# A Fourier mixing by its symmetry: 256 table columns in place of 512, mirrored tokens by a sum and a reversed difference

## The chip, the cores and the metric

The kernel runs on one core of one Trainium2 chip. Its time is the device time of one execution in microseconds (us). All values are 32-bit floats.

## What is computed

The program is two transformer blocks. The first has one layer (retention, a long convolution, a mixture of 32 experts). The second has two layers, and it runs on 256 tokens of 1,024 features, `x`, and on 256 context tokens, `ctx`. In the second block one quarter of the features of each layer goes through a Fourier mixing:

```
def fourier_mix(a):
    a4 = a.astype(jnp.float32).reshape(bsz, n, N_HEADS, GROUP_W // N_HEADS)   # 256 tokens, 4 heads of 64 channels
    f = jnp.fft.fft2(a4, axes=(1, 3), norm="ortho").real
    return f.reshape(bsz, n, GROUP_W).astype(a.dtype)
```

It is a transform over the 256 tokens and over the 64 channels of each head, of which the real part is kept. With C and S the cosine and sine tables of a transform, the real part is C(channels) C(tokens) minus S(channels) S(tokens). In the output token t, the first part takes the same value for t and for 256 - t, and the second part changes its sign. The other three quarters are a neighbourhood attention, a spatial gating and a differential attention. The four quarters together, 1,024 features, are multiplied by `w_out`, and the result is added to `x`. A feed-forward follows. The context goes through the same in layer 0 alone.

## The kernel before

**Layout.** Features lie on the 128 partitions, tokens along the free dimension. The quarter of the Fourier mixing is two tiles (j = 0, 1) of 128 features and 256 tokens. A 32-bit product of TensorE is two instructions in the trace, each with a weight load, so four products are eight instructions.

**The mixing takes three places**: once for the context, and once in each layer for the latent tokens. Each has four steps.
- The token transform (`L1588` for the context, `L2734` in `token_transform`): for each j, two products over the halves of the tokens, with 512 columns of the table `token_dft`. The first 256 columns are the cosines, the others the sines. The result fills a PSUM bank (4 and 5 for the context, 0 and 1 for the layers).
- The copy to SBUF (`L1723`; `spectrum`, `L3156`): VectorE, one instruction of 512 columns for each j.
- The channel transform (`L1596`; `channel_transform`, `L2743`): for each j, two products of 256 columns with the table `channel_dft`, one with the cosines and one with the negative sines. They add up in PSUM, in the same two banks.
- The copy to `yT` (`L1689`, `L3048`): ScalarE, 256 columns for each j. It raises the semaphore `four`.

**What sets the order.** Each engine runs its own list of instructions, written out by hand, and semaphores join the lists. The weights come through a ring of ten 1 MB slots in SBUF. SyncE issues their loads in a fixed order (`load_ahead`, `L282`), each as soon as the products on the slot's former contents are done.

**The context's mixing** stands inside the expert stage. There TensorE alternates between products of the experts (`L2015`, `L2037`) and of the context (`ctx_pe`, its products in `ctx_tile`, `L1546`). The token transform is in step (1, 3), the channel transform in step (2, 3). The products of the tiles 16 and 17 (step (3, 0) and (3, 1)) write to the banks 4 and 5, so they wait for `four`. VectorE has nothing of the context to do in step (2, 3) (`ctx_dve`); its next instruction there is the copy of an expert's output (`L2464`).

**In a layer** TensorE first does the products with `w_in` (`in_tile`), among them the attention's scores (`L2687`). The last steps of the attention, 12 units of it, stand behind the last of these products. I call this stretch the layer's tail. TensorE's order in it is: in layer 0 the transposes of a unit (`L2718`, into the banks 6 and 7), the token transform, a product of the attention with the values (`L2706`, written to bank 3), the transposes of two more units, then `heads_norm` (`L2763`), `gating_units` (`L2755`), the channel transform, the last product of the attention (`L2706`), and the products with `w_out` (`out_products`, `L2782`, 128 instructions). In layer 1 all transposes are done ahead of the token transform. Each pair of transposes is copied out of the banks 6 and 7 by ScalarE (`L2992`, semaphore `pt`), and the next transposes and the products with the values wait for it. `gating_units` waits for `ln`, which VectorE raises at the end of `normed` (`L3148` to `L3151`). `normed` in turn waits for a square root by ScalarE (`deviation`, `L2998`), and in both layers it stands behind the two copies of the spectrum in VectorE's list. Behind `gated` (`L3165`, `L3166`), VectorE goes on with two reciprocals and two products (`L3334`, `L3335`), which raise `post`.

`out_products` goes over the first four output tiles in three rounds: the feature tiles 0, 1, 4 and 5 (behind `four` and `gated`), then 2 and 3 (behind `y`), then 6 and 7 (behind `post`).

Of the kernel before, what the change touches and what calls it, by code (L numbers as in the profile page):

```python
# [13 lines left out]
ALU = mybir.AluOpType  # L14
# [3 lines left out]
P = 128  # L18
D = 1024
DT = D // P  # L20
T = 256
TT = T // P
EPS = 1e-6
GRID_W = 64

# [42 lines left out]
CONST2 = [("swap", 128), ("cos", T), ("sin", T), ("token_dft", 1024),  # L68
# [11 lines left out]
def build(nc, a, out):  # L80

    ctx = ExitStack()
    with ctx:
# [1380 lines left out]
        with ExitStack() as b2:  # L1464
# [97 lines left out]

            def ctx_pe(pe, g, i):
# [5 lines left out]
                if g < CTX_IN + 4:  # L1569
                    n = 4 * (g + 1) + i  # L1570
                    if n < OUT_TILE:
# [4 lines left out]
                        if n in (16, 17):  # L1576
                            pe.wait_ge(K("four"), n - 15)
# [6 lines left out]
                    if g == 1 and i == 3:  # L1584
                        pe.wait_ge(K("evac_s"), 10)
                        for j in range(2):
                            for t in range(TT):
                                mm = pe.matmul(bank[4 + j][:, :], aT_c[:, t, j * P:(j + 1) * P],  # L1588
                                               C2("token_dft", t * 512, 512), start=t == 0, stop=t == 1)
                            mm.then_inc(K("tdft"), 1)  # L1590
                    if g == 2 and i == 3:
                        pe.wait_ge(K("spec"), 2)
                        pe.wait_ge(K("evac_s"), 14)
                        for j in range(2):
                            for q in range(2):
                                mm = pe.matmul(bank[4 + j][:, 0:T], C2("channel_dft", q * P, P),  # L1596
                                               spec_c[:, j, q * T:(q + 1) * T], start=q == 0, stop=q == 1)
                            mm.then_inc(K("cdft"), 1)
# [9 lines left out]
                elif 0 <= 4 * g + i - CTX_OUT < DT:  # L1608
                    n = 4 * g + i - CTX_OUT
                    w = chunk_tile(c, GW)  # L1610
                    if n == 0:
                        pe.wait_ge(K("four"), 2)
# [39 lines left out]
            def ctx_act(act, g, i):  # L1652

                if g < CTX_IN + 4:
# [31 lines left out]
                    if g == 2 and i == 3:  # L1686
                        for j in range(2):
                            act.wait_ge(K("cdft"), j + 1)
                            nc.scalar.copy(yT_c[:, j, :], bank[4 + j][:, 0:T]).then_inc(K("four"), 1)  # L1689
# [16 lines left out]
            def ctx_dve(dve, g, i):  # L1706
# [13 lines left out]
                elif g == 1 and i == 3:  # L1720
                    for j in range(2):
                        dve.wait_ge(K("tdft"), j + 1)
                        nc.vector.tensor_copy(spec_c[:, j, :], bank[4 + j][:, :]).then_inc(K("spec"), 1)  # L1723
# [8 lines left out]
                elif g == 2 and i == 2:  # L1732
# [6 lines left out]
                    tt(sv_c, sv_c, over_rows("ln_b"), ALU.add).then_inc(K("ln"), 1)  # L1739
                elif g == 3 and i >= 2:  # L1740
# [891 lines left out]
            with stage() as block:  # L2632
# [5 lines left out]
                def _(pe):  # L2638
# [90 lines left out]
                    def token_transform(l):  # L2729

                        pe.wait_ge(S("in_out"), IN_BEFORE[l] + len(TILES[l]))
                        for j in range(2):
                            for t in range(TT):
                                mm = pe.matmul(bank[j][:, :], aT[:, t, j * P:(j + 1) * P], C2("token_dft", t * 512, 512),  # L2734
# [3 lines left out]
                    def channel_transform(l):  # L2738

                        for j in range(2):  # L2740
                            pe.wait_ge(S("spec"), 2 * l + j + 1)
                            for q in range(2):
                                mm = pe.matmul(bank[j][:, 0:T], C2("channel_dft", q * P, P), spec[:, j, q * T:(q + 1) * T],  # L2743
                                               start=q == 0, stop=q == 1)
# [792 lines left out]
```

## Time and profile before

| | |
|---|---|
| three runs, us | 1708.40, 1710.29, 1719.87; median 1710.29 |
| profiled execution | span 1708.7 us, first to last instruction; the profile gives no other time of it |
| TensorE (PE) busy | 1648.6 us, 96% of the span |
| its weight loads (PEld) | 1225.0 us, 72% |
| VectorE (DVE) busy | 850.8 us, 50% |
| ScalarE (ACT) busy | 348.1 us, 20% |
| read from HBM | 472.91 MB, mean 277 GB/s over the span |

PE's busy time holds time in which a product waits inside the engine, so 96% does not mean that it works at its peak. The context's mixing lies at 452 to 483 us, the tail of layer 0 at 1101 to 1117 us, and that of layer 1 at 1452 to 1466 us.

### The profile page before, as it was taken

The numbers are of one execution on the slowest core, as the hardware profiler recorded it, in microseconds if no ns is written. First come the engines' busy times: TensorE is split into PE (matmuls) and PEld (weight loads), VectorE is DVE, ScalarE is ACT, GpSimd is POOL, SyncE is SP. The second block draws the span as 40 slices with busy tenths as digits, with TensorE's granted clock in tenths as the row PEclk, the third lists the DMA queues.
The fourth block names the chain that finished last, engine by engine and source line by source line (L and its number), as shares of the span: only waits on it lengthen the run. The fifth ranks groups of instructions, "written<-read, shape, count | busy, mean of one in ns | idle before, by whom it ended". The sixth has DMA issues, their size and how long they took to land. (4 is left out here: it accounts for less than half of the span.)

```text
span 1708.7 us, 22809 instructions
## 1 busy us (share of the span) xinstructions
PE 1648.6 (96%) x9519; PEld 1225.0 (72%) x9519; DVE 850.8 (50%) x1757; ACT 348.1 (20%) x750; POOL 0.2 (0%) x4
## 2 busy tenths in 40 slices
PE   5999999999999999999999999999999999999997
PEld 4688887887754666766667667689955687799653
DVE  5499887774134220111011045647887445477755
ACT  4210113123224121000000033522200135122100
POOL 0000000000000000000000000000000000000000
PEclk9999999999998999999999999999999999999998
DMA  9655998576999999999999994233677221227610
GB/s 374 289 219 203 380 374 326 210 289 258 420 384 374 422 421 421 421 421 421 422 421 421 421 406 166 75 103 144 248 295 294 100 100 73 99 100 303 231 57 25
DMA packets 62672, 475.45 MB, mean 278 GB/s; under 512 B 7816, under 2 KB 11305, under 8 KB 12905
## 3 DMA queue, kind: packets, MB, share of 16 engines
q1 hardware_dynamic: 61336, 472.70, 68.5%
q8 instruction: 76, 1.25, 0.3%
q10 hardware_dynamic: 1232, 1.28, 0.3%
q14 instruction: 28, 0.22, 0.0%
HBM read 472.91 MB, written 1.05 MB: 277 GB/s over the span
## 5 line engine op out<-in xcount | busy, mean ns | idle before, releaser
L1546 PE MATMUL bank<-hT,ring 128*128 128x256 f32 x704 | 159.0, 382 | 5.6 <-issue 2.8
L1546 PEld LDWEIGHTS bank<-hT,ring 128*128 128x128 f32 x704 | 131.7, 190 | 39.5 <-issue 13.7
L761 PE MATMUL bank<-hT,ring 128*128 128x256 f32 x704 | 152.9, 379 | 0.0
L761 PEld LDWEIGHTS bank<-hT,ring 128*128 128x128 f32 x704 | 133.7, 190 | 19.4 <-issue 1.0
L2015 PE MATMUL bank<-ring,rowsT 128*32 128x512 f32 x1008 | 118.4, 602 | 0.3 <-DMA ring<-in_expert_w 0.3
L2820 PE MATMUL bank<-ring,second_work 128*128 128x512 f32 x192 | 97.2, 593 | 0.6 <-DVE tmp L3206 0.6
L1546 PE MATMUL bank<-tmp,ring 128*128 128x256 f32 x384 | 86.5, 382 | 1.6 <-DMA ring<-in_w_ff 1.0
L1546 PEld LDWEIGHTS bank<-tmp,ring 128*128 128x128 f32 x384 | 71.9, 190 | 20.2 <-issue 7.5
L2661 PE MATMUL bank<-hT,ring 128*128 128x256 f32 x320 | 73.5, 386 | 3.5 <-ACT dfk L2962 3.1
L2015 PEld LDWEIGHTS bank<-ring,rowsT 128*32 128x32 f32 x1008 | 28.4, 110 | 64.4 <-issue 62.0
L653 DVE SCALAR_TENSOR_TENSOR ring<-ring,tmp 128x1024 f32<-128x1024 f32 x60 | 71.3, 1221 | 2.7 <-DMA ring<-in_ada_wT 2.5
L2661 PEld LDWEIGHTS bank<-hT,ring 128*128 128x128 f32 x320 | 61.0, 194 | 13.1 <-issue 5.0
L2659 PE MATMUL bank<-ring,hT 128*128 128x256 f32 x288 | 65.1, 379 | 0.0
L2820 PEld LDWEIGHTS bank<-ring,second_work 128*128 128x128 f32 x192 | 36.2, 190 | 34.0 <-issue 32.3
L2843 PE MATMUL bank<-cT,tmp 128*128 128x128 f32 x448 | 59.4, 275 | 0.8 <-DVE tmp L3234 0.8
L2037 PE MATMUL bank<-ring,moe_hidden 128*32 128x512 f32 x512 | 58.9, 596 | 1.1 <-DMA ring<-in_expert_w 1.1
L2659 PEld LDWEIGHTS bank<-ring,hT 128*128 128x128 f32 x288 | 53.7, 190 | 8.4 <-issue 1.0
L1546 PE MATMUL bank<-ctx_work,ring 128*128 128x256 f32 x256 | 57.8, 382 | 1.4 <-DMA ring<-in_w_ff 1.4
L1546 PEld LDWEIGHTS bank<-ctx_work,ring 128*128 128x128 f32 x256 | 47.9, 190 | 13.5 <-issue 5.0
L1762 DVE SCALAR_TENSOR_TENSOR cT<-bank,mod,cT 128x256 f32<-128x256 f32 x8 | 3.9, 484 | 107.7 <-PE bank L1546 107.7
L2782 PE MATMUL bank<-tmp,ring 128*128 128x256 f32 x256 | 55.8, 380 | 0.0
L2843 PEld LDWEIGHTS bank<-cT,tmp 128*128 128x128 f32 x448 | 54.5, 192 | 1.2 <-DVE tmp L3234 1.2
(574 smaller groups left out, 2607.5 us busy)
## 6 DMA issues: line engine op xcount, KB each, us to landing
ring<-in_expert_w SPq DMA_DIRECT2D x190, 1024.0 KB, 15.7
ring<-in_w_ff SPq DMA_DIRECT2D x64, 1024.0 KB, 11.7
ring<-in_ada_wT SPq DMA_DIRECT2D x22, 2048.0 KB, 10.4
ring<-in_w_ff_pairs SPq DMA_DIRECT2D x32, 1024.0 KB, 8.9
ring<-in_w_in SPq DMA_DIRECT2D x29, 1024.0 KB, 8.9
ring<-in_w_in SPq DMA_DIRECT2D x13, 2048.0 KB, 9.8
ring<-in_ada_w SPq DMA_DIRECT2D x11, 2048.0 KB, 14.3
ring<-in_w_out SPq DMA_DIRECT2D x12, 1024.0 KB, 7.1
```

Source lines behind the costliest of these rows:

```text
L653: nc.vector.scalar_tensor_tensor(out=w if m == len(conds) - 1 else products_out, in0=w, scalar=1.0, in1=cond_rows[conds[m]], op0=ALU.mult, ...
L761: mm = pe.matmul(dst, w, x, start=k == 0, stop=k == len(products) - 1)
L1546: mm = pe.matmul(ctx_bank(i)[:, 0:T], w, x, start=part == n == 0, stop=part == parts - 1 and n == len(products) - 1)
L1762: nc.vector.scalar_tensor_tensor(out=cT[:, n, :], in0=ctx_bank(FF2_TILE + n)[:, 0:T], scalar=mods[1][:, 40 + n, 1:2], in1=cT[:, n, :], op0 ...
L2015: mm = pe.matmul(up[m][x * CAP:(x + 1) * CAP, :], rowsT[:, 2 * n + k, x * CAP:(x + 1) * CAP], w[:, x, :], start=n == k == 0, stop=n == 3 a ...
L2037: mm = pe.matmul(up[1 - half_d][x * CAP:(x + 1) * CAP, :], hidT[:, h, x * CAP:(x + 1) * CAP], w[:, x, :], start=h == 0, stop=h == HT - 1)
L2659: mm = pe.matmul(dst, x[:, t], w[:, k, :], start=k == 0, stop=k == DT - 1)
L2661: mm = pe.matmul(dst, w[:, k, t], x, start=k == 0, stop=k == DT - 1)
L2782: mm = pe.matmul(out_bank(n), w[:, k, (n % 2) * P:(n % 2 + 1) * P], yT[:, k, :], start=k == 0, stop=k == DT - 1)
L2820: return pe.matmul(bank[SEVEN_BANK[name]][:, :], a_side, b_side, start=j == 0, stop=j == PAIRS - 1)
L2843: mm = pe.matmul(up_bank(p, UP_AT[n]), q[w][:, k, :], q[x][:, k, :], start=k == 0, stop=k == 3)
```

## The change

FOLD is 128. `token_dft` becomes 256 columns: the cosines of the tokens 0 to 128 (129 columns) and the sines of the tokens 1 to 127. So the token transform has 256 columns, its copy has 256 columns, and the whole table c2 is 256 KB smaller. The channel transform no longer adds up: the cosines are multiplied with the first 129 columns and the negative sines with the other 127, each into its own columns. For both j they now go to one bank, bank 4 for the context and bank 6 in the layers, so in the layers the channel transform waits for all of the attention's copies out of bank 6 (`pt`). ScalarE copies the 129 even columns of both j in one instruction (semaphore `even`). Then VectorE makes the rest, in two instructions of 2 x 127 columns (`mirrored`): the tokens 255 down to 129 as even minus odd, written in reversed order, and then the tokens 1 to 127 as even plus odd. It raises `four` once. In the layers it does this between `gated` and the reciprocals. `out_products` takes the feature tiles 4 and 5 first and waits for `four` only then. In the layers `token_transform`, `spectrum` and ScalarE's copy change in the same way as the context's, which the diff below shows.

```
-CONST2 = [("swap", 128), ("cos", T), ("sin", T), ("token_dft", 1024),
+CONST2 = [("swap", 128), ("cos", T), ("sin", T), ("token_dft", 2 * T),
...
+            def folded(b):
+                return b[:, :].rearrange("p (j t) -> p j t", j=2)
+
+            def channel_products(pe, dst, s):
+                pe.matmul(dst[:, 0:FOLD + 1], C2("channel_dft", 0, P), s[:, 0:FOLD + 1], start=True, stop=True)
+                return pe.matmul(dst[:, FOLD + 1:T], C2("channel_dft", P, P), s[:, FOLD + 1:T], start=True, stop=True)
+
+            def mirrored(dve, y, parts):
+                odd = parts[:, :, FOLD + 1:T]
+                all_of(dve, nc.vector.tensor_tensor(y[:, :, T - 1:FOLD:-1], y[:, :, 1:FOLD], odd, ALU.subtract))
+                return nc.vector.tensor_tensor(y[:, :, 1:FOLD], y[:, :, 1:FOLD], odd, ALU.add)
...
 @@ ctx_pe @@
-                        if n in (16, 17):
-                            pe.wait_ge(K("four"), n - 15)
+                        if n == 16:
+                            pe.wait_ge(K("four"), 1)
...
-                                mm = pe.matmul(bank[4 + j][:, :], aT_c[:, t, j * P:(j + 1) * P],
-                                               C2("token_dft", t * 512, 512), start=t == 0, stop=t == 1)
+                                mm = pe.matmul(bank[4 + j][:, 0:T], aT_c[:, t, j * P:(j + 1) * P],
+                                               C2("token_dft", t * T, T), start=t == 0, stop=t == 1)
...
-                            for q in range(2):
-                                mm = pe.matmul(bank[4 + j][:, 0:T], C2("channel_dft", q * P, P),
-                                               spec_c[:, j, q * T:(q + 1) * T], start=q == 0, stop=q == 1)
-                            mm.then_inc(K("cdft"), 1)
+                            mm = channel_products(pe, folded(bank[4])[:, j, :], spec_c[:, j, 0:T])
+                        mm.then_inc(K("cdft"), 1)
...
 @@ ctx_act and ctx_dve @@
-                        for j in range(2):
-                            act.wait_ge(K("cdft"), j + 1)
-                            nc.scalar.copy(yT_c[:, j, :], bank[4 + j][:, 0:T]).then_inc(K("four"), 1)
+                        act.wait_ge(K("cdft"), 1)
+                        nc.scalar.copy(yT_c[:, 0:2, 0:FOLD + 1], folded(bank[4])[:, :, 0:FOLD + 1])\
+                            .then_inc(K("even"), 1)
...
-                        nc.vector.tensor_copy(spec_c[:, j, :], bank[4 + j][:, :]).then_inc(K("spec"), 1)
+                        nc.vector.tensor_copy(spec_c[:, j, 0:T], bank[4 + j][:, 0:T]).then_inc(K("spec"), 1)
...
+                elif g == 2 and i == 3:
+                    dve.wait_ge(K("even"), 1)
+                    mirrored(dve, yT_c[:, 0:2, :], folded(bank[4])).then_inc(K("four"), 1)
...
 @@ channel_transform @@
                         for j in range(2):
                             pe.wait_ge(S("spec"), 2 * l + j + 1)
...
+                            if j == 0:
+                                pe.wait_ge(S("pt"), TURNS * (l + 1))
+                            mm = channel_products(pe, folded(bank[6])[:, j, :], spec[:, j, 0:T])
+                        mm.then_inc(S("cdft"), 1)
...
 @@ out_products @@
+                        FIRST_K = (4, 0)
...
-                                               start=k == 0, stop=k == DT - 1)
+                                               start=k == FIRST_K[n >= 4], stop=k == DT - 1)
...
-                        pe.wait_ge(S("four"), 2 * (l + 1))
                         pe.wait_ge(S("gated"), 2 * (l + 1))
                         for n in range(4):
-                            some(n, (0, 1, 4, 5))
+                            some(n, (4, 5))
+                        pe.wait_ge(S("four"), l + 1)
+                        for n in range(4):
+                            some(n, (0, 1))
...
 @@ VectorE, once for each layer @@
                         gated(l)
+                        dve.wait_ge(S("even"), l + 1)
+                        mirrored(dve, yT[:, 0:2, :], folded(bank[6])).then_inc(S("four"), 1)
                         dve.wait_ge(S("droot"), l + 1)
...
-        "token_dft": tile(np.concatenate([np.cos(a1), np.sin(a1)], 1)),
+        "token_dft": tile(np.concatenate([np.cos(a1)[:, 0:FOLD + 1], np.sin(a1)[:, 1:FOLD]], 1)),
```

## Rows read from the trace of the kernel before

**Rows 1.** The page: the span, and the DMA share in forty slices of 42.7 us.
```profile
span 1708.7 us, 22809 instructions
...
DMA  9655998576999999999999994233677221227610
```

**Rows 2.** The chain of waits, layer 0's tail: start us, length us, engine, tile, line, count.
```profile
1102.58 3.44 PE bank L2734 x8
1106.01 1.88 PE bank L2706 x16
...
1112.68 1.93 PE bank L2743 x8
...
1116.48 27.82 PE bank L2782 x128
```

**Rows 3.** The same chain in layer 0's feed-forward: products of 257 and of 128 columns.
```profile
1147.34 8.28 PE bank L2866 x38
...
1161.25 73.53 PE bank L2843 x656
```

**Rows 4.** Instructions in order of time, layer 0's tail: start us, length us; idle before, releaser.
```profile
1103.96 1.07 ACT L2992 COPY second_work<-bank 128x512 f32<-128x512 f32 x2
...
1108.52 1.07 ACT L2992 COPY second_work<-bank 128x512 f32<-128x512 f32 x2 [0.21 <-PE bank L2718]
...
1109.73 1.06 PE L2718 MATMUL bank<-base,second_work 128*128 128x128 f32 x8 [0.82 <-ACT second_work L2992]
...
1110.40 1.07 ACT L2992 COPY second_work<-bank 128x512 f32<-128x512 f32 x2 [0.81 <-PE bank L2718]
...
1113.78 0.37 ACT L3048 COPY tmp<-bank 128x256 f32<-128x256 f32 x1 [1.39 <-PE bank L2743]
1113.96 1.75 DVE L3334 RECIPROCAL second_work<-second_work 128x256 f32<-128x256 f32 x1
```

**Rows 5.** Instructions in order of time, layer 1's tail.
```profile
1455.75 0.30 ACT L2998 ACTIVATE lnst<-lnst,eps 128x2 f32<-128x2 f32 x1
...
1457.24 0.69 DVE L3156 COPY tmp<-bank 128x512 f32<-128x512 f32 x1 [1.02 <-PE bank L2734]
1457.85 0.15 DVE L3148 RECIPROCAL lnst<-lnst 128x2 f32<-128x2 f32 x1
...
1460.23 1.09 PE L2755 MATMUL bank<-sgu_w,second_work 128*64 128x128 f32 x16 [2.17 <-DVE second_work L3151]
...
1462.26 0.43 DVE L3166 TENSOR_TENSOR tmp<-second_work 128x256 f32<-128x256 f32 x1
```

**Rows 6.** Groups by line and shape, VectorE: a sum of SBUF and PSUM; busy us, mean ns.
```profile
L3242 DVE TENSOR_TENSOR second_work<-tmp,bank 128x256 f32<-128x256 f32 x28 | 11.7, 418 | 0.8 <-ACT tmp L3068 0.8
```

**Rows 7.** Instructions in order of time, the context's transform beside the experts.
```profile
452.25 3.60 PE L1588 MATMUL bank<-c,ctx_work 128*128 128x512 f32 x8
...
481.04 1.89 PE L1596 MATMUL bank<-tmp,c 128*128 128x256 f32 x8
...
486.43 3.72 PE L1546 MATMUL bank<-ring,hT 128*128 128x256 f32 x16
...
486.57 0.69 DVE L2464 COPY yb<-bank 128x512 f32<-128x512 f32 x1 [13.06 <-PE bank L2037]
```

**Rows 8.** Windows: busy us of PE, PEld, DVE, ACT, POOL; clock; DMA share; GB/s.
```profile
513.00:516.00 3.00, 1.33 (x12) 0.30 (x4) 1.43 (x5) 2.96 (x7) 0.00 (x0) 1.00 1.01 415
...
519.00:522.00 3.00, 3.00 (x14) 1.17 (x12) 1.73 (x5) 0.00 (x0) 0.00 (x0) 0.50 1.01 421
...
540.00:545.00 5.00, 5.00 (x43) 2.53 (x41) 0.69 (x1) 0.98 (x3) 0.00 (x0) 0.96 0.33 84
...
1455.00:1460.00 5.00, 3.06 (x8) 1.03 (x6) 3.35 (x6) 1.72 (x3) 0.00 (x0) 1.00 0.40 170
```

**Rows 9.** Waits from 440 to 546 us, DMA queue and PE: us, times, longest.
```profile
SPq L282 <- PE bank L1546: 36.8, 5, 8.6
...
PE bank L2025 <- DVE moe_hidden L2454: 2.0, 1, 2.0
```

More of the change, by code:

```diff
@@ L24 @@
 GRID_W = 64
+FOLD = T // 2
 HEADS = 4
@@ L1611, in ctx_pe @@
                     if n == 0:
-                        pe.wait_ge(K("four"), 2)
+                        pe.wait_ge(K("four"), 1)
                         pe.wait_ge(K("y"), 4)
@@ L2733, in token_transform @@
                             for t in range(TT):
-                                mm = pe.matmul(bank[j][:, :], aT[:, t, j * P:(j + 1) * P], C2("token_dft", t * 512, 512),
+                                mm = pe.matmul(bank[j][:, 0:T], aT[:, t, j * P:(j + 1) * P], C2("token_dft", t * T, T),
                                                start=t == 0, stop=t == 1)
@@ L2741, in channel_transform @@
                             pe.wait_ge(S("spec"), 2 * l + j + 1)
-                            for q in range(2):
-                                mm = pe.matmul(bank[j][:, 0:T], C2("channel_dft", q * P, P), spec[:, j, q * T:(q + 1) * T],
-                                               start=q == 0, stop=q == 1)
-                            mm.then_inc(S("cdft"), 1)
+                            if j == 0:
+                                pe.wait_ge(S("pt"), TURNS * (l + 1))
+                            mm = channel_products(pe, folded(bank[6])[:, j, :], spec[:, j, 0:T])
+                        mm.then_inc(S("cdft"), 1)
                     def gating_units(l):
@@ L3045, in _ @@
                                                      bias=eps[:, 0:1]).then_inc(S("droot"), 1)
-                                for j in range(2):
-                                    act.wait_ge(S("cdft"), 2 * l + j + 1)
-                                    nc.scalar.copy(yT[:, j, :], bank[j][:, 0:T]).then_inc(S("four"), 1)
+                                act.wait_ge(S("cdft"), l + 1)
+                                nc.scalar.copy(yT[:, 0:2, 0:FOLD + 1], folded(bank[6])[:, :, 0:FOLD + 1])\
+                                    .then_inc(S("even"), 1)
                             attend(l, s)
@@ L3155, in spectrum @@
                         dve.wait_ge(S("tdft"), 2 * l + j + 1)
-                        nc.vector.tensor_copy(spec[:, j, :], bank[j][:, :]).then_inc(S("spec"), 1)
+                        nc.vector.tensor_copy(spec[:, j, 0:T], bank[j][:, 0:T]).then_inc(S("spec"), 1)
                     def gated(l):
```

## The prediction

> **What bounds the kernel now.** I went first through the page's slices [rows 1]: from the eleventh slice to the twenty-fourth (427 to 1025 us) the DMA share stands at its top digit, and in the layers behind it far lower. So the context's mixing, at 452 to 483 us, lies in a stage that loads may bound, and the two mixings of the layers lie where they don't. Next I read the chain of waits in the tail of layer 0 [rows 2]: it stays on TensorE, through the token transform, the channel transform and the products with `w_out`, which begin just as the last product of the attention ends. What is taken from TensorE there can move the end, if nothing else is late. The instructions in order of time say what else is late. In layer 0 the product with the values and each new set of transposes stand right behind ScalarE's copies of the transposed scores [rows 4]; in layer 1 TensorE waits 2.17 us at `gating_units` for VectorE's `normed`, which begins only after the second copy of the spectrum [rows 5]. Last I read the windows and waits of the expert stage [rows 8, 9].
>
> **What a product costs.** From the chain: eight instructions of 512 columns take 3.44 us, 0.430 each; 128 of 256 columns take 27.82 us, 0.217 each [rows 2]; 656 of 128 columns take 73.53 us, 0.112 each, weight loads included [rows 3]. So a token transform loses 8 x (0.430 - 0.217) = 1.70 us of TensorE and a channel transform 8 x (0.217 - 0.112) = 0.84 us. The new channel products have 129 and 127 columns. The nearest rows are those of 128 columns below (0.112) and 256 above (0.217), and a run of 257 columns at 8.28 / 38 = 0.218 says that an odd count costs nothing visible [rows 3]. I take 0.112. No row shows an output that begins on an odd column; at the upper bound the channel transform gains nothing, which is 3 x 0.84 = 2.5 us less in all.
>
> A page of the Trainium skill speaks against this edit: "PSUM — Partial Sum Buffer", section Specifications (TRN2), says that PSUM is reached in 8-byte lines and that a pattern with gaps slows matmuls; 127 columns without gaps that begin on column 129 start in the middle of such a line. By that rule, stretched to this case, the sum would be that of the upper bound.
>
> **Layer 0.** The token transform would end at 1102.58 + 8 x 0.217 = 1104.32 instead of 1106.01. The product behind it needs ScalarE's copies, which end at 1103.96 + 1.07 = 1105.03 and do not move; TensorE follows such a copy by 0.14 us (1108.52 + 1.07 to 1109.73) [rows 4]. It starts at 1105.17: of the 1.70 us, 0.84 remains. What follows up to the channel transform hangs on TensorE and moves with it. The new wait for `pt`: the last copies end at 1111.47 [rows 4], so 1110.63 with the shift, and the channel transform comes to its place at 1112.68 - 0.84 = 1111.84. The wait is covered by 1.2 us, in which TensorE does `heads_norm` and `gating_units`. With 0.84 us off the channel transform, the products with `w_out` begin 1.68 us earlier, at 1114.80.
>
> Is `four` there in time? The channel transform ends at 1111.84 + 0.90 = 1112.74. One copy by ScalarE (0.37, the 256-column row [rows 4]; 258 columns here), two sums by VectorE (0.42 each, 256 columns from SBUF and PSUM [rows 6]) and three handovers of 0.14 give 1114.4. It is asked for after the first round, 16 instructions or 3.5 us past 1114.80, at 1118.3. No row shows a reversed write. From below it costs the 0.42 of the plain sum; from above I take the slowest row of VectorE on 256 columns, the reciprocal at 1.75 [rows 4]. Two at 1.75 put `four` at 1117.1, still in time, so either price is hidden under the round over the tiles 4 and 5. Were that cover gone, the 1.6 us from channel transform to `four` would stand in the open, less the 1.88 us of the attention's last product. Behind the wait for `even` VectorE holds the two reciprocals and products that raise `post`: they start at 1114.4 instead of 1113.1 and need 2 x 1.75 and two products at about 0.42, some 4.3 us; `post` is asked for after three rounds, 10.4 us past 1114.80. The wait that was moved within `out_products` gains nothing by itself, since these products did not wait before.
>
> **Layer 1.** The second copy of the spectrum starts 1.70 us earlier, at 1455.54, and with 256 columns takes about 0.42 [rows 6] in place of 0.69 us. That ends at 1455.96; what is late next is ScalarE's square root, which ends at 1456.05 [rows 5] and doesn't move. `normed` begins at 1456.08 in place of 1457.85, 1.77 us earlier, and TensorE's wait before `gating_units` keeps its length and moves by as much. With the channel transform: 1.77 + 0.84 = 2.61 us. `gated` ends at 1462.69 - 1.77 = 1460.9 [rows 5], ahead of the products with `w_out` at 1465.1 - 2.6 = 1462.5.
>
> **The context.** TensorE saves 1.70 us at 452 and 0.84 at 481 us, 2.54 in all. `four` is ready at 481.04 - 1.70 + 0.90 + 1.6 = 481.9 and tile 16 asks for it at 486.43 - 2.54 = 483.9 [rows 7]. VectorE was idle for 13.06 us there [rows 7], so the two new sums delay nothing. Does the saving reach the end? Up to 546 us TensorE waits for no load at all, while the DMA queue waits for TensorE to free slots, 36.8 us on one line alone [rows 9], and the DMA share falls to 0.33 at 540 to 545 us [rows 8]. The ring runs dry because TensorE is late. An earlier TensorE frees the slots earlier, the loads restart earlier, and from there they run without a gap to the stage's end [rows 1]. So I take the full 2.54 us; the bounds are 0 and 2.54. The 256 KB less of tables are worth 0.6 us at 415 GB/s, but they lie ahead of the place where the ring runs dry, so I take nothing.
>
> **Sum.** 2.54 + 1.68 + 2.61 = 6.8 us. The profiled span of 1708.7 us becomes 1701.9. The span stands 1.6 us below the median of the runs, 1710.3, so the time is 1703.5 us, 0.4% less.
>
> **The rivals.**
> - *The context's saving is hidden by the loads.* For it: 421 us long the DMA share is at its top. Against it: the gap at 540 us [rows 8]. Saving 1.68 + 2.61 = 4.3 us: 1706.0.
> - *The odd-column products cost what long ones cost* (the skill's rule above). For it: no row shows such an output. Against it: 257 columns cost no more than 256. Saving 6.8 - 2.5 = 4.3: 1706.0.
> - *More than the sum.* After the attention beside the experts left TensorE only 1.33 us busy in 3, its granted clock went from 1.00 to 0.50, its lower level of 1.2 GHz, for all of 519 to 522 us, with shares of it at either side [rows 8]. Work that comes earlier may miss part of this stretch; two such stretches at half clock are worth about 1.5 us each, 3 in all: 1700.5.
> - *Slower: the emptier tails lose the clock.* TensorE has less to do in the tails. In layer 1 it is already busy for only 3.06 us of 5, at a clock of 1.00 [rows 8]. If the clock fell to 1.2 GHz there and stayed so through one round of `out_products`, 27.82 us of work would take twice as long: 1703.5 + 27.8 = 1731 at worst, and 1717 if it stayed for half of it. It decides from 6.8 us of lost work on. Against it: the wait in layer 1 keeps its length, and in layer 0 the new gap is 0.85 us.
>
> **How the numbers follow.** The forecast has a chance of 0.55, the hidden context 0.18, the dear odd columns 0.08, more than the sum 0.11, the slower case 0.05; 0.03 are left for what I don't see. The range from 1699 to 1711 us takes in the first four and the scatter of a median. It leaves out the slow case and a run like the highest of before, 1719.9. The runs of before lie 0.7% apart, and about 1% is what a measurement of this kernel can tell from no change. Faster by over 1% would be under 1693, 17 us: two and a half times the sum, chance 0.03. Slower by over 1% is the far end of the clock's rival: 0.03. Within 1%: 0.94.
>
> **What would show it.** In the profile after: token transforms of eight instructions in 1.74 us and channel transforms in 0.90; in layer 0 a gap of about 0.85 us between token transform and the product with the values, ended by ScalarE `L2992`; in layer 1 `normed` released by the square root, and `gating_units` about 2.9 us after the token transform's end; no wait of `out_products` for `four`; the gap in the DMA at 540 us earlier by 2.5 us, and the second block's start with it. I am wrong if TensorE waits for `mirrored`, if the channel products keep 0.217, or if the layers begin at the same time as before.

## The result

The changed kernel takes 1700.37 us (median of 8 runs, 1698.16 to 1705.24); the kernel before took 1710.63 us in 8 runs beside them. The ratio is 0.9931, 95% interval 0.9912 to 0.9951: 10.3 us less by the medians, 0.7%. I forecast 1703.5 in a range of 1699 to 1711, that is 6.8 us less. The time lies in the range, near its lower end, and within 1%; but the gain is half as large again as the sum. The rival "more than the sum" had 1700.5 and a chance of 0.11.

The profiled execution, in the lines that answer to [rows 1] (the span; the DMA share in forty slices):

```profile
span 1703.3 us, 22811 instructions
...
DMA  9755997576999999999999994233577222227610
```

Its span is 5.4 us shorter. It was the slowest of its eight runs (1705.24, 1.9 us more than its span), so this one trace shows less than the medians. The loads' share keeps its shape.

**The context**, TensorE and VectorE in order of time (start us, length us), beside [rows 7]:

```profile
452.16 1.89 PE L1603 MATMUL bank<-c,ctx_work 128*128 128x256 f32 x8
...
479.25 0.39 PE L1569 MATMUL bank<-tmp,c 128*128 128x129 f32 x2
479.47 0.39 PE L1570 MATMUL bank<-tmp,c 128*128 128x127 f32 x2
...
480.75 0.42 DVE L1575 TENSOR_TENSOR tmp<-tmp,bank 128x254 f32<-128x254 f32 x1 [9.03 <-ACT tmp L1701]
481.20 0.42 DVE L1576 TENSOR_TENSOR tmp<-tmp,bank 128x254 f32<-128x254 f32 x1
...
483.80 3.72 PE L1547 MATMUL bank<-ring,hT 128*128 128x256 f32 x16
```

The token transform takes 1.89 us instead of 3.60. The starts of the channel products lie 0.22 us apart for two instructions, 0.11 each, whether 129 or 127 columns and whether the output begins on an odd column. The reversed difference costs the 0.42 us of the plain sum. Tile 16 starts 2.63 us earlier, where 2.54 were forecast. The gap in the DMA at 540 us was to come 2.5 us earlier; instead it all but closes, with a DMA share of 0.91 where [rows 8] has 0.33:

```profile
540.00:545.00 5.00, 5.00 (x48) 1.49 (x44) 0.00 (x0) 1.00 (x2) 0.00 (x0) 1.00 0.91 338
```

**The tail of layer 0**, beside [rows 2, 4]:

```profile
1098.43 1.89 PE L2750 MATMUL bank<-c,second_work 128*128 128x256 f32 x8
1101.09 1.95 PE L2722 MATMUL bank<-second_work,nav 128*64 128x256 f32 x16 [0.77 <-ACT second_work L3011]
...
1107.76 0.49 PE L1569 MATMUL bank<-tmp,c 128*128 128x129 f32 x2
...
1108.96 0.38 ACT L3066 COPY tmp<-bank 128x258 f32<-128x258 f32 x1 [1.42 <-PE bank L1570]
...
1109.82 0.42 DVE L1576 TENSOR_TENSOR tmp<-tmp,bank 128x254 f32<-128x254 f32 x1
...
1110.73 5.45 PE L2799 MATMUL bank<-tmp,ring 128*128 128x256 f32 x24
```

As forecast: a gap of 0.77 us ended by ScalarE's copy, and `four` ready at 1109.82 + 0.42 = 1110.24, before the products with `w_out` even start. The tail as a whole got 1.70 us shorter (1.68 forecast).

**The tail of layer 1**, beside [rows 5]:

```profile
1450.24 1.89 PE L2750 MATMUL bank<-c,second_work 128*128 128x256 f32 x8
...
1452.39 0.29 ACT L3017 ACTIVATE lnst<-lnst,eps 128x2 f32<-128x2 f32 x1
1452.72 0.17 DVE L3167 RECIPROCAL lnst<-lnst 128x2 f32<-128x2 f32 x1
...
1455.11 1.72 PE L2771 MATMUL bank<-sgu_w,second_work 128*64 128x128 f32 x16 [2.12 <-DVE second_work L3170]
...
1457.35 0.64 PE L1570 MATMUL bank<-tmp,c 128*128 128x127 f32 x2
...
1460.66 7.61 PE L2799 MATMUL bank<-tmp,ring 128*128 128x256 f32 x34
```

`normed` is released by the square root, as forecast. But the gating products behind the wait take 1.72 us instead of 1.09, and the channel products 0.64 instead of 0.39. From the token transform's start to `w_out` it is 10.42 us, 1.04 less than before, where 2.61 were forecast. The windows show the clock (columns as in [rows 8]):

```profile
1449.00:1454.00 5.00, 3.99 (x21) 2.85 (x19) 2.06 (x5) 3.71 (x6) 0.00 (x0) 1.00 0.59 210
1454.00:1459.00 5.00, 3.89 (x26) 3.32 (x28) 2.63 (x6) 0.12 (x1) 0.00 (x0) 0.66 0.02 3
```

Behind the wait the granted clock was at its lower level, 1.2 GHz, for part of the second window. I call such a stretch a fall.

So the three terms of work are in place but for this fall, and by the medians more than their sum arrived. **Theory "the clock":** the rest is stretches at 1.2 GHz that the kernel before runs through and the changed one does not. **Rivals:** the work terms are worth more than I summed, or something else in the layers or the context gained. In the expectations "the sum" says that the saved work is all there is, and "something else" is the last of these rivals.

### The profile page after: what moved, and what is told of

It reads as the page before. It is cut to its first block and busy times, and to the rows that moved or that the text cites. A ratio compares the mean times of both kernels' runs of the same rounds, so it can differ in the third digit from the quotient of the medians.

```text
span 1703.3 us, 22811 instructions
## 1 busy us (share of the span) xinstructions
PE 1641.3 (96%) x9519; PEld 1224.9 (72%) x9519; DVE 851.7 (50%) x1763; ACT 346.6 (20%) x747; POOL 0.2 (0%) x4
```

## The experiments

The kernel before ran again beside five groups of these kernels: 105 runs, mean 1711.4 us, mean granted clock 0.9918. Below, "less than before" is against this mean; behind each mean and difference stands its 95% interval, worked out from the scatter of the runs.

**e1 and e2: one part of the change alone.** The table stays at 1024 columns; the 256 wanted ones are read as 129 and 127:

```
+for at_d, at_s, width in ((0, 0, FOLD + 1), (FOLD + 1, T + 1, FOLD - 1)):
+    for t in range(TT):
+        mm = pe.matmul(bank[4 + j][:, at_d:at_d + width], aT_c[:, t, j * P:(j + 1) * P],
+                       C2("token_dft", t * 512 + at_s, width), start=t == 0, stop=t == 1)
```

> The kernel before with the change in the context's mixing alone; the layers keep their old transforms, and the table keeps its 1024 columns (the 256 wanted columns are read from it as 129 and 127). Theory 'the sum' (what TensorE saves is all there is): 2.5 us less than before, about 1708. Theory 'the clock in the context's attention' (work that comes earlier there misses part of the stretch at 1.2 GHz): the profiled pair lost 5.1 us to the lower clock between 514 and 541 us before and 1.7 us after, 3.4 less, so 2.5 + 3.4 = 5.9 us less, about 1705, and the lower clock in its trace lasts 4 us or less between 510 and 541 us. Theory 'hidden by the loads': no change.

> The kernel before with the change in the two layers' mixing alone. 'The sum': 1.7 + 2.6 = 4.3 us less than before, about 1706. 'The clock in the context's attention': also 4.3 at most, since nothing ahead of layer 0 moves, or 2.7 where the clock falls in the tail of layer 1 as it did in the profile of the change (1.7 + 1.0). A third theory, that the gain beyond the sum sits in the layers: 7 us or more.

Measured: e1 1706.5 ± 1.0 us (10 runs), 4.9 less than before, twice its 2.5 and nearer the 5.9 of "the clock". e2 1703.6 ± 1.8 (6 runs), 7.9 less, as the theory had it that puts the excess into the layers (7 or more). In the trace of e2 the tails got shorter by 1.70 and 2.60 us, so the work terms are the forecast ones to a tenth of a microsecond. Both parts gain more than their work, if e2's six runs can be trusted (see h4).

**e3 and e4: the clock held in the context.** Spare products into an idle bank in two waits of TensorE beside the context's attention; the second is a wait for the experts' hidden rows:

```
+    if s == 5:
+        pe.wait_ge(S("moe_silu"), 2)
+        for _ in range(4):
+            pe.matmul(bank[0][:, 0:T], ident, hT[:, 0, cs], start=True, stop=True)
     pe.wait_ge(K("pt"), u)
...
+    if q == 1:
+        for _ in range(4):
+            pe.matmul(up[0][:, 0:T], ident, hT[:, 0, cs], start=True, stop=True)
     pe.wait_ge(S("moe_hid"), q + 1)
```

> The kernel before with four spare products of 256 columns (1.7 us) in each of two waits of TensorE in the context's attention, 1.79 us at the transposes and 1.96 us before the turning of the hidden rows; they write a bank that is free there. 'The clock in the context's attention': without these idle stretches the clock stays up, and the 5.1 us that the lower clock cost between 514 and 541 us go: 3 to 5 us less than before. 'The sum': the clock there decides nothing about the end, no change (0 to 0.3 us more).

> The changed kernel with the same spare products in the same two waits. 'The clock in the context's attention': 1.7 us less than the changed kernel, and 6.8 us less than e3, which is the sum of the prediction. 'The sum': as the changed kernel, and 10 us less than e3.

Measured: e3 1708.2 ± 0.9 (12 runs), 3.3 ± 1.0 less than before, for work added. e4 1700.4 ± 2.8 (6 runs), where the changed kernel itself has 1701.0 (14 runs); whether it gained the 1.7 us of "the clock" these six runs don't tell. The two stand 7.8 ± 2.8 us apart, which is nearer 6.8 than 10 but takes in both. So e3 speaks against "the sum", by which nothing was to change, and the difference does not decide yet.

**f1 to f4: four waits filled.** f1 is the kernel before, f2 the changed one, f3 has the change in the layers alone, and f4 is the changed kernel with nothing added. To the products of e3 were added seven in the wait at the start of layer 1 and four ahead of the gating of layer 1:

```
     if first_x and l == 1:
+        if k == 0:
+            for _ in range(7):
+                pe.matmul(dst, ident, hT[:, 0, cs], start=True, stop=True)
         pe.wait_ge(S("h"), DT + k + 1)
...
-    pe.wait_ge(S("ln"), l + 1)
     pe.wait_ge(S("exp"), 2 * UNITS * (l + 1))
     pe.wait_ge(S("y"), 4 * l + 3)
+    if l == 1:
+        for _ in range(4):
+            pe.matmul(bank[3][:, 0:T], ident, hT[:, 0, cs], start=True, stop=True)
+    pe.wait_ge(S("ln"), l + 1)
```

> The kernel before with spare products in four waits of TensorE: the two of the context's attention (1.7 us each), the wait of 3.13 us for the normed rows at the start of layer 1 (seven products, 3.0 us) and that of 2.17 us ahead of the gating in layer 1 (1.7 us). Theory 'the clock' (each of these waits can be followed by a stretch at 1.2 GHz, and what the change gains beyond its sum is that fewer of them fall on it): 1.7 us more are gained than with two waits filled, so about 5.5 us less than before, and the granted clock of the run rises from 0.992 to 0.996. Theory 'something else in the layers': as with two waits filled, 3.8 us less than before.

> The changed kernel with the same spare products in the same four waits. 'The clock': 6.8 us less than f1, the sum of the prediction, since neither kernel has a stretch at 1.2 GHz left in these places; that is about 1699. 'Something else in the layers': 9 us or more less than f1.

> The change in the layers alone, with the same spare products in the same four waits. 'The clock': 4.3 us less than f1 and 2.5 us more than f2, the two terms of the prediction. 'Something else in the layers': 7 us or more less than f1, as e2 stood 8.4 us below the kernel before.

> The changed kernel again, beside the others on the same chip: 10 to 11 us less than the kernel before by both theories. 'The clock': its trace shows stretches at 1.2 GHz behind some of the four waits, not the same ones as the first profile (513, 1353 and 1455 us); 1 to 3 us more than f2.

Measured: f1 1710.6 ± 0.9, f2 1704.0 ± 2.3, f3 1707.6 ± 1.7, f4 1701.2 ± 1.7 (ratio to the kernel before 0.9942, 0.9925 to 0.9958). f4 and the first 8 runs make 14 of the changed kernel, mean 1701.0 ± 1.3. The levels miss: f1 gained 0.9 us, not 5.5, and f2 is 2.8 us slower than f4 where it was to be faster. The traces of f1 and f3 say why. TensorE in order of time at the start of layer 1, f1:

```profile
1356.05 3.26 PE L2665 MATMUL bank<-hT,base 128*128 128x256 f32 x14 [3.17 <-ACT dfk L2975]
1359.14 4.05 PE L2671 MATMUL bank<-hT,ring 128*128 128x256 f32 x18
```

and f3:

```profile
1355.59 6.11 PE L2680 MATMUL bank<-hT,base 128*128 128x256 f32 x14 [3.17 <-ACT dfk L2994]
```

The seven products stand behind the wait and not in it: TensorE waits for ScalarE's copy of a key tile (`dfk`), one instruction ahead of where I put them. They cost 3.1 us, and 6 at the lower clock. What f1, f2 and f3 still tell is their differences: f1 to f2 6.5 ± 2.4, as the sum has it (6.8), and f1 to f3 3.0 ± 1.8 (4.3 by "the clock", 7 or more by "something else"). f4, the changed kernel again, shows the tail of layer 1 without a fall:

```profile
1449.73 1.89 PE L2750 MATMUL bank<-c,second_work 128*128 128x256 f32 x8
...
1454.60 1.09 PE L2771 MATMUL bank<-sgu_w,second_work 128*64 128x128 f32 x16 [2.12 <-DVE second_work L3170]
...
1458.59 1.78 PE L2799 MATMUL bank<-tmp,ring 128*128 128x256 f32 x7
```

Same wait, 2.12 us; the gating takes 1.09 us, and from token transform to `w_out` it is 8.86 us, 2.60 less than before: the forecast term.

**g1 to g4: the same, with the seven products ahead of the right wait, for all four combinations.**

```
+    first_x = n == next(i for i, t in enumerate(TILES[l]) if t[0] == "x")
+    if first_x and l == 1:
+        for _ in range(7):
+            pe.matmul(bank[7][:, 0:T], ident, hT[:, 0, cs], start=True, stop=True)
     if n >= 2 and not (l == 1 and n in (4, 5)) ...:
         pe.wait_ge(S("in_out"), IN_BEFORE[l] + n - 1)
```

> As f1, the kernel before with spare products in four waits, but the seven products at the start of layer 1 now stand ahead of the wait of 3.13 us (in f1 they stood behind it and cost 3.1 us). 'The clock': f1 less 3.1 us, that is 1707; the granted clock of its runs is above that of the kernel before (0.992). 'Something else in the layers': as with two waits filled, 1708.

> The same four waits filled, with the change in the context alone. 'The clock': with the clock held, the context is worth its 2.5 us against g1, not the 5.2 us by which e1 stood below the kernel before. 'Something else': 5 us less than g1.

> The same four waits filled, with the change in the layers alone. 'The clock': 4.3 us less than g1, not the 7.8 us by which the mean of e2 stood below the mean of the kernel before. 'Something else in the layers': 7 us or more less than g1.

> The same four waits filled, with the whole change. 'The clock': 6.8 us less than g1, about 1700, and no more than 2 us from the changed kernel as it is. 'Something else': 10 us or more less than g1.

TensorE in g1 at the same place: the spare products fill the time and cost nothing.

```profile
1352.11 3.19 PE L2656 MATMUL bank<-hT,base 128*128 128x256 f32 x14
1355.35 5.02 PE L2672 MATMUL bank<-hT,ring 128*128 128x256 f32 x22
```

Measured: g1 1705.4 ± 1.8, g2 1703.4 ± 1.2, g3 1702.5 ± 2.1, g4 1700.4 ± 1.4. The kernel before gains 6.1 ± 1.8 us from having these four waits filled, with more work on TensorE; the changed kernel gains 0.6 ± 1.7, no more than its scatter. The four traces show no fall behind these waits. With them filled the context is worth 2.0 ± 1.9 us (2.5 forecast), the layers 2.9 ± 2.4 (4.3) and both 5.0 ± 2.0 (6.8). The 10 us of "something else" lie outside: nothing is gained beyond the work where the waits are filled.

**h1 to h4: which wait, and is e2 real?** h1 has only the products at the start of layer 1, h2 only those ahead of the gating, h3 both of these in e2's kernel, h4 is e2's kernel again.

> The kernel before with spare products in one wait alone, that of 3.13 us at the start of layer 1 (seven products, 3.0 us). 'The clock': two waits in the context are worth 3.2 us (the mean of e3 against that of the kernel before), all four 6.0 (g1), so the two in layer 1 are worth 2.8; as the profile of the kernel before shows a stretch at 1.2 GHz behind this one (1359 to 1363 us, 1.7 us lost) and none behind the other, 1.7 to 2.8 us less than before. 'Something else in the layers': no change.

> The kernel before with spare products only in the wait of 2.17 us ahead of the gating in layer 1 (four products, 1.7 us). 'The clock': 0 to 1.1 us less than before, what the start of layer 1 leaves of the 2.8. 'Something else in the layers': no change.

> The change in the layers alone, with spare products in the two waits of layer 1 and none in the context. 'The clock': e2 stood 7.8 us below the kernel before, 3.5 more than its sum of 4.3, because it already misses the stretches behind these two waits; filling them then gains nothing more: 1703.5, as e2. If it gains 2.8 us again (1700.8), the excess of e2 is not in these waits.

> The change in the layers alone, again: 'the clock' and 'something else' both 7.8 us less than the mean of the kernel before if e2 was no chance; if the excess of e2 was the scatter of six runs, 4.3 to 6 us. Its trace tells whether a stretch at 1.2 GHz lies at 1353 to 1363 us and at 1453 to 1460 us (e2 had none).

Measured: h1 1708.5 ± 2.5 (3.0 less than before), h2 1712.0 ± 1.2 (0.6 more), h3 1704.2 ± 1.9 (7.2 less), h4 1706.4 ± 2.2 (5.0 less). The start of layer 1 is worth 3.0 ± 2.5 us, the gating nothing (0.6 ± 1.3 more). h4 shows that e2's excess was in large part the scatter of six runs: e2 and h4 together, 18 runs, stand 6.0 ± 1.7 us below the kernel before, against 4.3 forecast. h3 came where "the clock" put it, but that expectation rested on e2's excess and has lost its ground.

h1 and h2 are the same program up to layer 1. TensorE in order of time in the context's attention, h1:

```profile
516.31 0.63 PE L1807 MATMUL bank<-base,ctx_work 128*128 128x128 f32 x4 [1.78 <-ACT ctx_work L1852]
516.87 1.06 PE L2015 MATMUL bank<-ring,rowsT 128*32 128x512 f32 x8
```

and h2:

```profile
516.39 0.63 PE L1807 MATMUL bank<-base,ctx_work 128*128 128x128 f32 x4 [1.79 <-ACT ctx_work L1852]
516.95 1.85 PE L2015 MATMUL bank<-ring,rowsT 128*32 128x512 f32 x8
```

The same wait to a hundredth; once the clock stays up behind it, once it falls and eight instructions take 1.85 us instead of 1.06. Whether it falls is not a property of the program alone. The Trainium skill, "TensorE: Matmul & The Clock Gate", section "What's actually happening", says that the gate does not start anew with a kernel, so that the place of a change varies between runs of the same kernel. These two traces fit that, with a fall behind the wait in one and none in the other; they do not show why.

Windows of 20 us over that attention, h2 (as the kernel before has it, compare the 0.50 in [rows 8]):

```profile
510.00:530.00 20.00, 18.21 (x112) 5.97 (x104) 10.08 (x31) 12.42 (x38) 0.00 (x0) 0.83 1.01 422
530.00:550.00 20.00, 17.93 (x136) 9.73 (x136) 6.35 (x17) 6.43 (x20) 0.00 (x0) 0.91 0.78 308
```

the changed kernel:

```profile
510.00:530.00 20.00, 17.94 (x117) 6.31 (x116) 10.99 (x32) 11.79 (x41) 0.00 (x0) 0.91 1.01 422
530.00:550.00 20.00, 17.99 (x130) 9.69 (x130) 6.49 (x16) 6.74 (x14) 0.00 (x0) 1.00 0.97 386
```

and g1, the kernel before with its waits filled:

```profile
510.00:530.00 20.00, 19.89 (x141) 8.18 (x143) 12.78 (x40) 13.53 (x41) 0.00 (x0) 1.00 1.01 422
530.00:550.00 20.00, 19.66 (x144) 10.24 (x136) 5.64 (x14) 8.13 (x20) 0.00 (x0) 1.00 1.01 420
```

The time lost to the lower clock is 20 us times what the clock lacks to 1.00: 3.4 + 1.8 = 5.2 us in h2, 1.8 in the changed kernel, nothing in g1. Over all traces with these waits open: with the old timing 5.2 (before), 3.4 (e2), 0 (h1), 5.2 (h2), 3.4 (h3), 5.2 (h4) and 0 (i2, below), mean 3.2; with the context's new timing 1.8 each time (after, e1, f4, i1). In g1 the DMA share at 530 to 550 us is full again, so the gap of [rows 8] goes as well.

**i1 and i2: what is left in the changed kernel, and the old timing put back.** Both are the changed kernel. i1 has the seven products at the start of layer 1 alone. i2 computes the context's two transforms twice over:

```
+for _ in range(2):
     for t in range(TT):
         mm = pe.matmul(bank[4 + j][:, 0:T], aT_c[:, t, j * P:(j + 1) * P], C2("token_dft", t * T, T), ...)
...
+for _ in range(2):
     mm = channel_products(pe, folded(bank[4])[:, j, :], spec_c[:, j, 0:T])
```

> The changed kernel with the seven spare products ahead of the wait at the start of layer 1 alone. That wait was worth 3.0 us in the kernel before (h1, by the means). The two traces of the changed kernel show a stretch at 1.2 GHz behind it, 3.4 and 1.7 us lost. 'The clock': 1.5 to 3 us less than the changed kernel's mean of 1701.0 if these traces are typical; 0.6 or less if they are not, since all four waits together gave the changed kernel 0.6 us (g4).

> The changed kernel with the context's two transforms computed twice over, so that TensorE gets back the 2.6 us that the change took from it there and the attention behind it begins as late as before, with all else as changed. 'The sum': 2.6 us more than the changed kernel's mean of 1701.0, 1703.6. 'The clock': also the longer stretches at 1.2 GHz behind the attention's waits come back (five of six traces with the old timing lost 3.3 to 5.2 us there, three with the new one 1.7 to 1.8), so 4 to 6 us more, 1705 to 1707. 'Hidden by the loads': no change.

Measured: i1 1700.5 ± 2.9 (5 runs), 0.5 ± 2.8 less than the changed kernel. That is the second branch of its expectation, that the two traces (3.4 and 1.8 us lost at 1350 to 1370 us) are not typical, but five runs don't exclude the first. They hardly can be typical: they are of the slowest of eight and the slowest of six runs, both at a mean clock of 0.992, and the 14 runs have 0.9943. i2 1706.5 ± 3.0 (11 runs), 5.4 ± 3.1 more than the changed kernel: within "the clock" (4 to 6), but the interval takes in the sum's 2.6. Its mean clock fell to 0.9914 from 0.9943. Its one trace, with a span of 1702.2 us below that mean, has no fall in the context; its falls lie behind the two waits of layer 1. So i2 leans to the theory and does not decide.

**All kernels in one account.** The work is what the forecast's terms give for each kernel (with -3.1 for the misplaced products of f1 to f3). The clock column is the mean granted clock of the runs less 0.9918, times 1705 us; it is an upper bound, since a low clock costs nothing where TensorE idles, and it is measured in the same runs as the time, so the table is an account and no forecast.

| kernel | runs | mean clock | work | clock | together | measured |
|---|---|---|---|---|---|---|
| changed (with f4) | 14 | 0.9943 | 6.8 | 4.3 | 11.1 | 10.4 |
| e1 context alone | 10 | 0.9932 | 2.5 | 2.5 | 5.0 | 4.9 |
| e2, h4 layers alone | 18 | 0.9932 | 4.3 | 2.4 | 6.7 | 6.0 |
| e3 before, 2 waits | 12 | 0.9936 | 0 | 3.1 | 3.1 | 3.3 |
| e4 changed, 2 waits | 6 | 0.9947 | 6.8 | 5.0 | 11.8 | 11.1 |
| f1 before | 12 | 0.9937 | -3.1 | 3.4 | 0.3 | 0.9 |
| f2 changed | 7 | 0.9941 | 3.7 | 4.1 | 7.8 | 7.4 |
| f3 layers | 12 | 0.9933 | 1.2 | 2.7 | 3.9 | 3.9 |
| g1 before, 4 waits | 6 | 0.9950 | 0 | 5.5 | 5.5 | 6.1 |
| g2 context, 4 waits | 5 | 0.9966 | 2.5 | 8.3 | 10.8 | 8.1 |
| g3 layers, 4 waits | 6 | 0.9943 | 4.3 | 4.4 | 8.7 | 9.0 |
| g4 changed, 4 waits | 5 | 0.9944 | 6.8 | 4.5 | 11.3 | 11.0 |
| h1 before, start | 12 | 0.9940 | 0 | 3.8 | 3.8 | 3.0 |
| h2 before, gating | 12 | 0.9912 | 0 | -0.9 | -0.9 | -0.6 |
| h3 layers, both | 10 | 0.9928 | 4.3 | 1.8 | 6.1 | 7.2 |
| i1 changed, start | 5 | 0.9936 | 6.8 | 3.2 | 10.0 | 10.9 |
| i2 context twice | 11 | 0.9914 | 4.2 | -0.7 | 3.5 | 5.0 |

Fifteen of the seventeen kernels come within 1.1 us, i2 within 1.5; g2 is out by 2.7. That so many come so close is in part luck, as the mean clock counts falls wherever they are. Among the 105 runs of the kernel before, time and clock go together at two thirds of the table's factor (1.1 us for 0.001). And the traces show falls that the change has nothing to do with: at 20 to 40 us up to 5 us are lost, yet in the traces without a fall near 410 us the context's token transform starts at 452.2 to 453.1 us whether 0, 1.8 or 3.4 are. No version is better than the change as it stands: g4, e4 and i1 are level with it.

**Stretch by stretch.** What no mean shows, the traces do. The profiled pair, cut at the first product of each stretch:

| stretch | before, us | changed, us | less | forecast | lost to falls, before and changed |
|---|---|---|---|---|---|
| to the context's token transform | 452.25 | 452.16 | 0.1 | 0 | |
| from it to layer 0's first product | 572.81 | 567.74 | 5.1 | 2.5 | 5.2, 1.8 in the attention |
| to layer 0's token transform | 77.35 | 78.53 | -1.2 | 0 | 0, 0 |
| layer 0's tail, to `w_out` | 14.00 | 12.30 | 1.7 | 1.7 | 0, 0 |
| to layer 1's token transform | 337.19 | 339.51 | -2.3 | 0 | 1.8, 3.4 |
| layer 1's tail, to `w_out` | 11.46 | 10.42 | 1.0 | 2.6 | 0, 1.8 |
| to the end | 243.65 | 242.64 | 1.0 | 0 | see below |
| sum | 1708.7 | 1703.3 | 5.4 | 6.8 | |

Layer 0's first product, its first scores, and the kernel's last products, in the kernel before:

```profile
1025.06 7.14 PE L2661 MATMUL bank<-hT,ring 128*128 128x256 f32 x32 [0.32 <-PEq L307]
...
1044.63 1.14 PE L2687 MATMUL bank<-dfk,second_work 32*128 32x512 f32 x8 [0.35 <-DVE dfk L3104]
...
1696.28 3.43 PE L2772 MATMUL bank<-tmp,ones 128*128 128x256 f32 x10 [2.32 <-DVE tmp L3306]
```

and in the changed one:

```profile
1019.90 7.14 PE L2677 MATMUL bank<-hT,ring 128*128 128x256 f32 x32 [0.32 <-PEq L308]
...
1040.65 1.14 PE L2703 MATMUL bank<-dfk,second_work 32*128 32x512 f32 x8 [1.52 <-DVE dfk L3123]
...
1691.89 2.43 PE L2788 MATMUL bank<-tmp,ones 128*128 128x256 f32 x10 [2.32 <-DVE tmp L3325]
```

The second stretch settles the context. With the old timing it takes 568.4 us in the six traces without a fall in the attention (e3, f1, f3, g3, h1, i2), 571.2 where 3.4 us are lost (e2, h3) and 572.7 where 5.2 are (before, h2, h4). With the new timing it takes 566.6 without a fall (e4, f2, g2) and 567.3 with 1.8 lost (after, e1, f4, i1). (g1 and g4 have a fall of their own at 990 us and are left out. A fall near 615 us, which the changed kernel has too, costs nothing visible: f1 and f3 without it take 568.7 and 568.6 us, g3, h1 and i2 with it 568.3 to 568.7.) So the saved work is worth 1.7 ± 0.7 us there, less than the forecast 2.5, and with the old timing a lost microsecond of clock costs about 0.8. With the waits open the means are 571.0 and 567.3, 3.7 us apart, of which some 2.0 go with the falls.

How the work's part arrives shows in the DMA share. At 465 to 480 us it is 0.88 to 0.95 in all twelve traces with the old timing, i2 among them, and 1.00 to 1.01 in all eight with the new. SyncE issues the loads behind the context's transform at 469.79 us instead of 471.59. The changed kernel, and i2, which does the transforms twice:

```profile
465.00:480.00 15.00, 15.00 (x104) 11.42 (x103) 2.84 (x5) 3.18 (x6) 0.00 (x0) 1.00 1.01 417
...
465.00:480.00 15.00, 15.00 (x102) 11.32 (x101) 2.83 (x5) 2.81 (x5) 0.00 (x0) 1.00 0.91 348
```

The head of layer 0 gives 1.2 us back: TensorE waits 1.52 us instead of 0.35 for VectorE, and VectorE for the load of the bias table (`in_rpb`, 8.6 us instead of 7.4). In the nine traces with the context's waits filled this stretch takes 76.9 us, in the others 76.9 to 78.7. So filled waits gain up to 1.8 us there too, where no fall lies. At the end the last products take 1.0 to 1.7 us longer where a fall reaches them, in four of the eight traces with the old layers and two of the twelve with the new.

## Why the prediction was right or wrong

- **What a product costs: right.** 129 and 127 columns cost 0.11 us each, an output on an odd column the same. The rule of the Trainium skill, "PSUM — Partial Sum Buffer", section Specifications (TRN2), that a pattern with gaps slows matmuls, does not reach to this case by these rows: an unbroken row that starts in the middle of a line was not slowed.
- **Layer 0: right.** 1.70 us against 1.68 in all twelve traces with the new layers, the gap behind the token transform (0.77 against 0.85), its releaser, and `four` without a wait.
- **Layer 1: right in work, wrong where the clock falls.** 2.59 to 2.60 us against 2.61 in eight traces; 0.98 to 1.04 in the four (after, e4, h4, i2) in which the clock fell around the gating, out of seven with that wait open; with the old layers it fell there in one of four (e3). In the first trace that cost 1.6 us. This is the rival "slower" at work, at 1.6 us in place of its 14 to 28: the wait at the gating kept its length, 2.12 us, and the fall was short.
- **The context: right on TensorE, right in kind on the path, too high at the end.** 2.63 us were there at 483 us, but at layer 0's first product 1.7 ± 0.7 of the work's 2.54 us are left. That an earlier TensorE frees slots earlier and closes a pause of the loads was right. But the pause was another: the one at 465 to 480 us, not the one at 540. The latter comes with the falls (a share of 0.96 to 1.02 at 540 to 545 us in the traces without a fall there, 0.33 in the kernel before). So the loads' rival is right on part of the term. (It gave the top DMA share 421 us; by [rows 1] it lasts from 427 to 1025 us, 598 us.) What TensorE waits for behind 546 us the prediction left out: at 1040 us the load of the bias table took 1.2 us back.
- **The sum: the step that failed.** I let the clock stand as it was. The forecast counted what TensorE no longer does, at the full clock, and took the stretch of 519 to 522 us as fixed, so its term for the clock was nothing. The gain beyond the 6.8 us is 3.6 ± 1.3. Filling four waits is worth 6.1 ± 1.8 us in the kernel before (g1) and 0.6 ± 1.7 in the changed one (g4), and with them filled the change is worth no more than its work. The mean clock of the runs rose from 0.9918 to 0.9943, which is up to 4.3 us; one of the 105 runs before has 0.995 or more, and seven of the 14 after.
- **The rival "more than the sum": the right mechanism, and a time that is part luck.** It had 1700.5 and the chance of 0.11. It put all of its 3 us into the context's attention, where the traces show some 2.0; the rest came from elsewhere, and the work fell short by some 0.8.
- **What stays open.** Of the excess of 3.6 us, some 1.6 are not in the context. With the layers alone the excess is 1.7 ± 1.7, hardly clear of nothing, and the traces don't place it: at 1350 to 1370 us they lose 1.8 to 3.4 us with the old layers and 0 to 3.4 with the new. Whether a wait ends in a fall differs from execution to execution, and what decides it is not shown. Nor is it shown directly that the changed kernel's faster runs have no falls behind its waits, as its kept traces are of slow runs.

## What to carry to other kernels

Take the terms of work from rows, as here, but before you add them up ask at which waits TensorE's clock falls, and price a shift of the work by what those falls cost: in a kernel with 96% busy TensorE they made about a third of the gain. Look at the mean granted clock of every run beside its time; where two kernels differ in it, compare time and clock together, and test it by filling the wait with spare products into an idle bank. Put such products ahead of the wait that really holds (the trace names it), since one instruction too late they cost their full length. Last, cut the traces into stretches at the same instructions and compare stretch by stretch: a mean over the run mixes falls that cost time with falls that cost none.

## What was new about the hardware

The clock fell behind waits of TensorE of 1.8 to 3.1 us, and the same wait (1.78 and 1.79 us) was followed by a fall in one execution and by none in another. The falls behind these waits lost 1.8 to 3.4 us of full clock each. What that cost depends on the place: about 0.8 us for each lost one in the context's attention of the kernel before, nothing visible at 20 to 40 us for up to 3.4 lost. VectorE writes 254 columns in reversed order at the price of a plain sum, 0.42 us. TensorE writes 127 columns from column 129 on at the price of 128, 0.11 us an instruction.
